# Half-pair products of a chunked RWKV-7 stage, issued alternately to the four quarters of the matmul array

## The chip, the cores and the metric

One core of one Trainium2 chip runs the whole program. The metric is the device time of one execution in microseconds (us). Five engines work beside each other, each through its own list in order, and they wait for one another by semaphores: TensorE (matmuls, PE in the rows, its weight loads PEld), VectorE (DVE), ScalarE (ACT), GpSimd (POOL), and SyncE (SP), which issues transfers.

## The reference

The kernel computes one decoder layer over 512 tokens: a projection, sparse attention, RWKV-7 time mixing over 8 heads of 64 channels, an output projection and a mixture of 32 experts. The change touches the time mixing alone. Cut to what matters:

```
def step(S, inp):
    r_t, w_t, k_t, v_t, kk_t, a_t = inp
    sa = jnp.einsum("bhij,bhj->bhi", S, kk_t)
    S = (S * w_t[:, :, None, :]
         - sa[..., None] * (kk_t * a_t)[:, :, None, :]
         + v_t[..., None] * k_t[:, :, None, :])
    return S, jnp.einsum("bhij,bhj->bhi", S, r_t)
...
_, y = lax.scan(step, jnp.zeros((B, H, N, N), f32), xs)
```

## The kernel before

The scan is rewritten in chunks of 64 tokens (`CH`). Two heads of 64 channels lie on the 128 partitions and make a pair `p` (four pairs), and 512 tokens are 4 tiles `t` of 128, each of two chunks `x`. Within a chunk the removals of the delta rule form a lower triangular 64x64 matrix, which has to be inverted. All of it is float32, and every product of the profile's form 64*64 uses one quarter of the 128x128 array: `rows[0]` or `rows[1]` of its inputs' partitions choose the upper or lower half of the rows, the partitions of its output the left or right half of the columns. One such product leaves two matmul records in the trace, so a group of eight products (four tiles by two chunks) is shown as x16.

`rwkv` works on two pairs at a time (`for pr in two`), so the stretch described here runs twice. For each of the two pairs TensorE does, in this order: transposes by token (`by_token`); `chunk_products` (keys LT, L, AK, each for the half-pairs z = 0 and 1); then five levels b = 2, 4, 8, 16, 32 of the inversion. A level consists, for both pairs, of `turned` (key TT, a transpose by a product with the identity, not at b = 2) and `level_products` (key P), then `level_corrections` (key T), then one `reader` for each pair (keys RK, RB: four products of form 64*128, which use one row half and all columns; none at b = 32). After the levels come a last TT, `known_rows`, `removal`, `removed_rows`, `transitions` (keys MT and RA), `own_outputs`, and `contributions` (key KV, with two accumulated products for each place).

A key is one group of products into one of the eight PSUM banks, used in the order of the list `made`. `begin(key)` waits until the bank's last user was taken, `end` counts the group as done (`up`), and `take` in the engine named in `made` copies it out: ScalarE takes TT, W1, nAt, U and Yv, VectorE masks LT, L, AK (`mask_products`), P (`mask_level`, L1491) and the readers (`mask_reader`, L1485), subtracts T from the inverse (`correct`, L1498), and takes MT, RA and KV (L1520). In the first two pairs VectorE also does one step of the next two pairs' vectors (`vector_step`, L1435 to L1454) after each of the first sixteen corrections (levels 2 to 16).

Which quarters a group uses is set by `side`:

```
def side(z, x, b):
    return rows[x if b == 2 or z == 0 else 1 - x]
```

For z = 0, TT, P and T read row half x and write column half x: the two quarters on the diagonal. For z = 1 they cross over and use the other two, except at b = 2 and in the last TT, where both half-pairs use the diagonal. In MT, RA and KV the index i is the row half and hh the column half, so one group uses two quarters of the same row half.

Of the kernel before, what the change touches and what calls it, by code (L numbers as in the profile page):

```python
# [17 lines left out]
P = 128  # L18
T, D = 512, 1024
# [790 lines left out]
def rwkv(nc, m, A):  # L810
# [139 lines left out]
    with nc.Block() as block:  # L950
# [28 lines left out]
        def _(pe):  # L979
# [39 lines left out]
            def chunk_products(p):  # L1019
                beta, alpha, kappa = a[:, p, :], kk[:, p, :], zr[:, 4 + p, :]  # L1020
                for n, lhs, rhs in (("LT", beta, alpha), ("L", alpha, beta), ("AK", kappa, alpha)):
                    for z in range(2):
                        o = begin((n, p, z))
                        for t, x in chunks:
                            c = tokens(t, x)
                            mm = MM(o[rows[x], cols(t, CH)], lhs[rows[x ^ z], c], rhs[rows[x ^ z], c], start=True, stop=True)
                        end(mm)

            def reader(p, n, hh):
                lhs, rhs, r = (zr[:, 4 + p, :] if n == "RK" else a[:, p, :]), zr[:, p, :], rows[hh]  # L1030
                o = begin((n, p, hh))
                for t in range(NT):
                    mm = MM(o[:, tc[t]], lhs[r, tc[t]], rhs[r, tc[t]], start=True, stop=True)
                end(mm)

            def turned(key, src, to):
                o = begin(key)
                for t, x in chunks:
                    mm = MM(o[to(x), cols(t, CH)], src[rows[x], cols(t, CH)], m.ident_c[rows[x], :],
                            start=True, stop=True)  # L1040
                end(mm)

            def level_products(p, b):
                inv = Tm[p % 2]
                for z in range(2):
                    if b > 2:
                        wait_taken(pe, ("T", p, b // 2, z))
                        turned(("TT", p, b // 2, z), inv[:, z, :], lambda x: side(z, x, b))
                    else:
                        wait_taken(pe, ("L", p, z))  # L1050
                    o = begin(("P", p, b, z))
                    first = firsts(inv[:, z, :], b)
                    for t, x in chunks:
                        mm = MM(o[side(z, x, b), cols(t, HALF // 2)], LT[p % 2][rows[x], z, cols(t, CH)],
                                first[rows[x], t, :, :], start=True, stop=True)
                    end(mm)

            def level_corrections(p, b):
                for z in range(2):
                    wait_taken(pe, ("P", p, b, z))  # L1060
                    if b == 2:
                        pe.wait_ge(tt_ok, p + 1)
                    else:
                        wait_taken(pe, ("TT", p, b // 2, z))
                    o = begin(("T", p, b, z))
                    for t, x in chunks:
                        r = side(z, x, b)
                        mm = MM(o[rows[x], cols(t, HALF // 2)], TT[p % 2][r, z, cols(t, CH)],
                                Pm[p % 2][r, z, cols(t, HALF // 2)], start=True, stop=True)
                    end(mm)  # L1070

            def known_rows(p):
                o = begin(("W1", p))
# [27 lines left out]
            def transitions(p):  # L1101
                wait_taken(pe, ("betT", p))
                wait_taken(pe, ("nAt", p))
                for i in range(2):
                    o = begin(("MT", p, i))
                    for t in range(NT):
                        for hh in range(2):
                            mm = MM(o[rows[hh], cols(t, HD)], nAt[p % 2][rows[i], t, rows[hh]],
                                    betaE_tok[p % 2][rows[i], t, rows[hh]], start=True, stop=True)
                    end(mm)  # L1110
                for hh in range(2):
                    wait_taken(pe, ("RB", p, hh))
                for i in range(2):
                    o = begin(("RA", p, i))
                    for t in range(NT):
                        for hh in range(2):
                            mm = MM(o[rows[hh], cols(t, CH)], nAt[p % 2][rows[i], t, rows[hh]],
                                    RB[p % 2][rows[i], hh, tokens(t, i)], start=True, stop=True)
                    end(mm)

            def own_outputs(p):
                o = begin(("Yv", p))
# [8 lines left out]

            def contributions(p):
                wait_taken(pe, ("kapT", p))
                for i in range(2):
                    o = begin(("KV", p, i))
                    for t in range(NT):
                        for hh in range(2):
                            k = o[rows[hh], cols(t, HD)]
                            MM(k, kapE_tok[p % 2][rows[i], t, rows[hh]], v_tok[p % 2][rows[i], t, rows[hh]], start=True, stop=False)
                            mm = MM(k, betaE_tok[p % 2][rows[i], t, rows[hh]], nU[p % 2][rows[i], t, rows[hh]], start=False, stop=True)  # L1140
                    end(mm)

            for pr in two:
                for p in pr:
                    by_token(p)
                for p in pr:
                    chunk_products(p)
                for n, b in enumerate(LEVELS[1:]):
                    for p in pr:
                        level_products(p, b)  # L1150
                    for p in pr:
                        level_corrections(p, b)
                    for p in pr:
                        for x, i in readers[n:n + 1]:
                            reader(p, x, i)
                for p in pr:
                    for z in range(2):
                        wait_taken(pe, ("T", p, LEVELS[-1], z))
                        turned(("TT", p, LEVELS[-1], z), Tm[p % 2][:, z, :], lambda x: rows[x])
# [235 lines left out]
        def _(dve):  # L1395
# [126 lines left out]
            for pr in two:  # L1522
                ahead = [(p, i) for p in range(pr[1] + 1, min(pr[1] + 3, NP)) for i in range(8)]
                for p in pr:
                    add_bonus(p)
                for p in pr:
                    mask_products(p)
                for n, b in enumerate(LEVELS[1:]):
                    for p in pr:
                        for z in range(2):  # L1530
                            mask_level(p, b, z)
                    for p in pr:
                        for z in range(2):
# [4 lines left out]
                    for p in pr:  # L1538
                        for x, i in readers[n:n + 1]:
                            mask_reader(p, x, i)  # L1540
# [857 lines left out]
```

## Time and profile before

| | |
|---|---|
| time, median of 3 runs | 1663.01 us (1663.0 to 1663.19) |
| the profiled execution's own time | 1663.56 us |
| its span, first to last instruction | 1661.7 us |
| PE busy over the span | 1499.8 us (90%) |
| DVE busy over the span | 1001.4 us (60%) |
| mean granted clock of TensorE | 0.932 of full |

The two passes of the chunked stage lie at about 319 to 395 us and 395 to 463 us of the span; the experts follow later and take most of the time. Times in the rows below are microseconds from the span's start.

### The profile page before, as it was taken

The numbers are of one execution on the slowest core, as the hardware profiler recorded it, in microseconds if no ns is written. First come the engines' busy times: TensorE is split into PE (matmuls) and PEld (weight loads), VectorE is DVE, ScalarE is ACT, GpSimd is POOL, SyncE is SP. The second block draws the span as 40 slices with busy tenths as digits, with TensorE's granted clock in tenths as the row PEclk, the third lists the DMA queues.
The fourth block names the chain that finished last, engine by engine and source line by source line (L and its number), as shares of the span: only waits on it lengthen the run. The fifth ranks groups of instructions, "written<-read, shape, count | busy, mean of one in ns | idle before, by whom it ended". The sixth has DMA issues, their size and how long they took to land. (4 is left out here: it accounts for less than half of the span.)

```text
span 1661.7 us, 26835 instructions
## 1 busy us (share of the span) xinstructions
PE 1499.8 (90%) x10225; PEld 994.5 (60%) x10225; DVE 1001.4 (60%) x1330; ACT 668.1 (40%) x717; POOL 277.9 (17%) x242
## 2 busy tenths in 40 slices
PE   4999988899999459999999999999999999999991
PEld 4887765398955346655655655646646645645650
DVE  3369977784433485656656656656656646745754
ACT  4333344412211253453453544544534534634620
POOL 3001210243001111211211211202202202202110
PEclk8989889689999659999999999999999999999996
DMA  4221200100010359999999999999999999999986
GB/s 133 79 74 51 64 1 8 54 4 3 4 64 24 127 217 354 412 423 420 421 413 422 402 417 418 408 405 420 418 399 421 418 404 418 417 411 417 401 341 262
DMA packets 86194, 455.80 MB, mean 274 GB/s; under 512 B 13413, under 2 KB 27806, under 8 KB 36882
## 3 DMA queue, kind: packets, MB, share of 16 engines
q1 hardware_dynamic: 77808, 437.99, 65.2%
q0 software_dynamic: 7392, 16.79, 2.6%
q8 instruction: 48, 0.79, 0.2%
q10 hardware_dynamic: 930, 0.10, 0.0%
q14 instruction: 16, 0.13, 0.0%
HBM read 447.23 MB, written 16.78 MB: 279 GB/s over the span
## 5 line engine op out<-in xcount | busy, mean ns | idle before, releaser
L2235 DVE TENSOR_TENSOR weights_lo<-weights_raw,weights_hi 128x2048 fp32r<-128x2048 f32 x192 | 430.4, 2288 | 144.9 <-ACT weights_hi L2162 143.2
L2162 ACT ACTIVATE weights_hi<-weights_raw 128x2048 fp32r<-128x2048 f32 x192 | 357.6, 1905 | 42.5 <-DMA weights_raw<-in_exp_w_down 29.7
L2062 PE MATMUL bank<-weights_hi,gathered_parts 128*128 128x512 f32 x1024 | 256.8, 393 | 3.1 <-DVE gathered_parts L2242 3.1
L2082 PE MATMUL bank<-weights_raw,gathered_small 128*64 128x512 f32 x1024 | 230.3, 597 | 0.0
L2062 PEld LDWEIGHTS bank<-weights_hi,gathered_parts 128*128 128x128 f32 x1024 | 192.0, 189 | 52.4 <-issue 9.4
L2004 POOL TENSOR_TENSOR small<-small 128x1 f32<-128x1 f32 x48 | 56.7, 1182 | 821.9 <-DVE out_rows L2331 580.8
L2062 PE MATMUL bank<-weights_hi,activation_parts 128*128 128x512 f32 x512 | 137.4, 412 | 19.7 <-ACT weights_hi L2162 19.4
L2082 PEld LDWEIGHTS bank<-weights_raw,gathered_small 128*64 128x64 f32 x1024 | 69.3, 137 | 129.4 <-issue 125.6
L2062 PE MATMUL bank<-weights_lo,gathered_parts 128*128 128x512 f32 x512 | 137.5, 390 | 0.0
L2062 PEld LDWEIGHTS bank<-weights_hi,activation_parts 128*128 128x128 f32 x512 | 93.8, 193 | 52.8 <-ACT weights_hi L2162 29.3
L2082 PE MATMUL bank<-weights_raw,activation_small 128*64 128x512 f32 x512 | 120.4, 602 | 0.0
L2062 PEld LDWEIGHTS bank<-weights_lo,gathered_parts 128*128 128x128 f32 x512 | 96.7, 189 | 20.3
L2174 ACT ACTIVATE bank<-misc 128x512 f32<-128x512 f32 x32 | 19.3, 602 | 170.5 <-DVE misc L2282 170.5
L2062 PE MATMUL bank<-weights_lo,activation_parts 128*128 128x512 f32 x256 | 76.1, 421 | 5.8 <-DVE weights_lo L2235 5.8
L2282 DVE TENSOR_SCALAR misc<-bank 128x512 f32<-128x512 f32 x32 | 22.0, 688 | 87.9 <-PE bank L2102 87.9
L2299 DVE TENSOR_TENSOR activation_parts<-bank,activation_parts 128x512 fp32r<-128x512 f32 x32 | 22.1, 692 | 86.7 <-ACT activation_parts L2178 86.7
L2082 PEld LDWEIGHTS bank<-weights_raw,activation_small 128*64 128x64 f32 x512 | 32.5, 136 | 57.9 <-issue 57.9
L2062 PEld LDWEIGHTS bank<-weights_lo,activation_parts 128*128 128x128 f32 x256 | 47.7, 197 | 28.6 <-DVE weights_lo L2235 19.8
L389 PE MATMUL bank<-w_in_hi,x_hi 128*128 128x256 f32 x224 | 61.0, 306 | 4.1 <-DVE x_lo L571 4.1
L2178 ACT ACTIVATE activation_parts<-bank 128x512 fp32r<-128x512 f32 x32 | 19.1, 597 | 111.4 <-PE bank L2050 111.4
L564 DVE TENSOR_TENSOR w_in_lo<-ring,w_in_hi 128x2048 fp32r<-128x2048 f32 (+2 forms) x15 | 32.0, 2140 | 49.6 <-ACT w_in_hi L464 49.2
L389 PE MATMUL bank<-w_in_hi,x_lo 128*128 128x256 f32 x224 | 59.4, 298 | 0.0
(455 smaller groups left out, 2235.1 us busy)
## 6 DMA issues: line engine op xcount, KB each, us to landing
weights_raw<-in_exp_w_gu SPq DMA_DIRECT2D x256, 1024.0 KB, 12.6
weights_raw<-in_exp_w_down SPq DMA_DIRECT2D x128, 1024.0 KB, 12.6
ring<-in_w_in SPq DMA_DIRECT2D x13, 1024.0 KB, 5.2
weights_raw<-y_rows SPq DMA_DIRECT2D x16, 512.0 KB, 10.3
w<-in_w_out SPq DMA_DIRECT2D x4, 1024.0 KB, 6.2
h<-in_x SPq DMA_DIRECT2D x4, 512.0 KB, 4.9
xn_rows<-xh SPq DMA_DIRECT2D x4, 512.0 KB, 2.6
out<-h SPq DMA_DIRECT2D x4, 512.0 KB, 5.6
```

The source lines that it names most:

```text
L389: product = lambda x, w, k, **kw: nc.tensor.matmul(o, x[:, k, j * P:(j + 1) * P], w[:, k, :], **kw)
L564: V.tensor_tensor(view(m.win_lo, n), view(m.ring, n), view(m.win_hi, n).bitcast(F32), ALU.subtract).then_inc(lo_ok, 1)
L2004: G.tensor_tensor(m.nmx[:, 1:2], m.eps[:, 0:1], m.eps[:, 0:1], ALU.add).then_inc(turn, 1)
L2062: mm = MM(o[:, :], stationary, w[:, q, c0 + j * 512:c0 + (j + 1) * 512], start=first, stop=False)
L2082: mm = MM(o[SB * i:SB * (i + 1), :], stationary, w[:, 512 * i:512 * (i + 1)], start=first, stop=False)
L2162: C(w_hi[:, s % 4, :], raw8[:, j, :], ACT.Copy).then_inc(hi_ok, 1)
L2174: C(bank[i][:, :], glu[:, i * 512:(i + 1) * 512], ACT.Sigmoid, scale=ALPHA).then_inc(sigA, 1)
L2178: C(actA[0][:, 4 * i:4 * i + 4, :], bank[6 + i][:, :].rearrange("p (k s) -> p k s", k=4), ACT.Copy).then_inc(actA_hi, 1)
L2235: V.tensor_tensor(w_lo[:, s % 4, :], raw8[:, j, :], w_hi[:, s % 4, :].bitcast(F32), ALU.subtract).then_inc(lo_ok, 1)
L2282: V.tensor_scalar(glu[:, half[i]], bank[i][:, :], LIMIT, None, ALU.min).then_inc(gluA, 1)
L2299: V.tensor_tensor(actA[1][:, 4 * i:4 * i + 4, :], bank[6 + i][:, :].rearrange("p (k s) -> p k s", k=4), actA[0][:, 4 * i:4 * i + 4, :].bit ...
```

## The change

The products stay the same, with the same operands and the same banks' sizes; their order changes. Where the kernel issued the eight products of half-pair z = 0 and then those of z = 1, it now opens two banks and issues one product of each in turn (`both_halves`). The TT groups of both half-pairs come ahead of the P groups of both. A reader group of one pair is issued in turn with one of the other pair on the other row half (`i ^ p % 2`), and `four_quarters` does the same to MT, RA and KV over the row halves. A group therefore waits at its start for what both of its halves need, and both halves end together. VectorE's and ScalarE's lists keep their order, but for the index in `mask_reader`.

```diff
-                for z in range(2):
-                    made += [(("TT", p, b // 2, z), "act")] * (b > 2) + [(("P", p, b, z), "dve")]
+                made += [(("TT", p, b // 2, z), "act") for z in range(2)] * (b > 2)
+                made += [(("P", p, b, z), "dve") for z in range(2)]
...
-            for p in pr:
-                made += [((x, p, i), "dve") for x, i in readers[n:n + 1]]
+            made += [((x, p, i ^ p % 2), "dve") for x, i in readers[n:n + 1] for p in pr]
...
+            def both_halves(product):
+
+                for t, x in chunks:
                     for z in range(2):
...
+                        mm = product(z, t, x)
+                        if (t, x) == chunks[-1]:
+                            end(mm)
...
+            def readers_of(pr, n, i):
+                o = [begin((n, p, i ^ p % 2)) for p in pr]
                 for t in range(NT):
...
+                    for p in pr:
+                        lhs, r = (zr[:, 4 + p, :] if n == "RK" else a[:, p, :]), rows[i ^ p % 2]
+                        mm = MM(o[p % 2][:, tc[t]], lhs[r, tc[t]], zr[r, p, tc[t]], start=True, stop=True)
...
+            def turned(p, b, to):
+                for z in range(2):
+                    wait_taken(pe, ("T", p, b, z))
+                o = [begin(("TT", p, b, z)) for z in range(2)]
...
+                o = [begin(("P", p, b, z)) for z in range(2)]
+                first = [firsts(Tm[p % 2][:, z, :], b) for z in range(2)]
...
+            def four_quarters(product):
+
+                for t in range(NT):
+                    for hh in range(2):
+                        for i in range(2):
+                            mm = product(i, t, hh)
```

On TensorE, at the start of level 4 of the first two pairs, the rows stood like this before (`con` holds the identity, `ring` and `w` the buffers of the first and the second pair; a row without a wait that ends in x7 is the rest of its group):

```order
L1039 MATMUL bank1<-con_51,ring_54 64x64 [waits rwkv_taken_by_dve]
L1039 MATMUL bank1<-con_51,ring_54 64x64 x7
L1054 MATMUL bank2<-ring_54 64x32 [waits rwkv_taken_by_dve]
L1054 MATMUL bank2<-ring_54 64x32 x7
L1039 MATMUL bank3<-con_51,ring_54 64x64 [waits rwkv_taken_by_dve]
L1039 MATMUL bank3<-con_51,ring_54 64x64 x7
L1054 MATMUL bank4<-ring_54 64x32 [waits rwkv_taken_by_dve]
L1054 MATMUL bank4<-ring_54 64x32 x7
```

At the same place the changed program has these rows, cut out where TT (L1046 there) ends and P (L1057 there) begins:

```order
L1046 MATMUL bank1<-con_51,ring_54 64x64
L1046 MATMUL bank2<-con_51,ring_54 64x64
L1046 MATMUL bank1<-con_51,ring_54 64x64
L1046 MATMUL bank2<-con_51,ring_54 64x64
L1057 MATMUL bank3<-ring_54 64x32 [waits rwkv_taken_by_dve]
L1057 MATMUL bank4<-ring_54 64x32
L1057 MATMUL bank3<-ring_54 64x32
L1057 MATMUL bank4<-ring_54 64x32
```

TT of both half-pairs now stands ahead of P of both, and the rows go from bank to bank, each bank being one half-pair with its own two quarters.

On TensorE, the readers between level 2 and level 4 stood like this before, one pair's four products after the other's:

```order
L1033 MATMUL bank7<-w_53 128x128 [waits rwkv_taken_by_dve]
L1033 MATMUL bank7<-w_53 128x128 x3
L1033 MATMUL bank0<-w_53 128x128 [waits rwkv_taken_by_dve]
L1033 MATMUL bank0<-w_53 128x128 x3
L1039 MATMUL bank1<-con_51,ring_54 64x64 [waits rwkv_taken_by_dve]
```

In the changed program the two pairs take turns there (the reader's line is L1038):

```order
L1038 MATMUL bank7<-w_53 128x128 [waits rwkv_taken_by_dve]
L1038 MATMUL bank0<-w_53 128x128
L1038 MATMUL bank7<-w_53 128x128
L1038 MATMUL bank0<-w_53 128x128
L1038 MATMUL bank7<-w_53 128x128
L1038 MATMUL bank0<-w_53 128x128
```

Rows of bank 7 (first pair) read one row half and rows of bank 0 (second pair) the other.

## Rows read from the trace of the kernel before

**Rows 1.** Stretches: length, then busy us (count) by engine, PEclk, DMA, GB/s
```profile
333.00:342.00 9.00, 6.79 (x245) 6.27 (x242) 8.80 (x17) 0.60 (x2) 6.94 (x6) 0.87 0.02 5
342.00:350.00 8.00, 8.00 (x99) 7.71 (x96) 6.37 (x15) 0.00 (x0) 7.64 (x6) 0.50 0.01 2
```
**Rows 2.** PE in order of time, level 8 of the second pass: start, us, what
```profile
425.31 0.68 PE L1039 MATMUL bank<-con,ring 64*64 64x64 f32 x16
...
428.24 0.25 PE L1068 MATMUL bank<-ring 64*64 64x32 f32 x2
...
429.62 2.05 PE L1033 MATMUL bank<-w,xh 64*128 64x128 f32 x16
431.60 0.56 PE L1039 MATMUL bank<-con,ring 64*64 64x64 f32 x12
```
**Rows 3.** PE in order of time, known rows of the first pass
```profile
377.10 1.13 PE L1078 MATMUL bank<-misc,ring 64*64 64x64 f32 x32
378.04 1.13 PE L1078 MATMUL bank<-w 64*64 64x64 f32 x32
```
**Rows 4.** PE in order of time, P and T groups of level 4, second pass
```profile
421.94 0.25 PE L1068 MATMUL bank<-ring 64*64 64x32 f32 x2
...
422.02 0.23 PE L1068 MATMUL bank<-ring 64*64 64x32 f32 x2
422.05 0.22 PE L1054 MATMUL bank<-w 64*64 64x32 f32 x2
422.08 0.23 PE L1068 MATMUL bank<-ring 64*64 64x32 f32 x2
```
**Rows 5.** PE in order of time, MT and RA groups of the first pass
```profile
384.49 0.27 PE L1108 MATMUL bank<-w 64*64 64x64 f32 x2
...
385.08 0.27 PE L1117 MATMUL bank<-w 64*64 64x64 f32 x2
```
**Rows 6.** PE in order of time, scores in the attention
```profile
275.19 1.13 PE L699 MATMUL bank<-w 64*128 64x512 f32 x4
```
**Rows 7.** DVE in order of time, first pass, levels 4 to 32
```profile
354.96 0.29 DVE L1498 TENSOR_TENSOR ring<-ring,bank 128x128 f32<-128x128 f32 x1
355.17 0.68 DVE L1447 TENSOR_TENSOR w<-w,xh 128x512 f32<-128x512 f32 x1
...
359.69 0.48 DVE L1491 TENSOR_TENSOR ring<-bank,con 128x128 f32<-128x128 f32 x2
...
361.26 0.29 DVE L1498 TENSOR_TENSOR ring<-ring,bank 128x128 f32<-128x128 f32 x1
...
374.52 0.56 DVE L1498 TENSOR_TENSOR ring<-ring,bank 128x128 f32<-128x128 f32 x2
```
**Rows 8.** DVE in order of time, second pass: the last mask of P
```profile
428.68 0.29 DVE L1491 TENSOR_TENSOR w<-bank,con 128x128 f32<-128x128 f32 x1 [0.44 <-PE bank L1054]
```
**Rows 9.** PE in order of time, second pass: P, T and readers of level 2
```profile
408.84 1.06 PE L1054 MATMUL bank<-w 64*64 64x32 f32 x16 [0.75 <-DVE w L1478]
409.71 1.91 PE L1068 MATMUL bank<-ring 64*64 64x32 f32 x32
411.43 1.90 PE L1068 MATMUL bank<-w 64*64 64x32 f32 x32
413.26 3.78 PE L1033 MATMUL bank<-w 64*128 64x128 f32 x16
416.97 1.12 PE L1039 MATMUL bank<-con,ring 64*64 64x64 f32 x16
```
**Rows 10.** DVE in order of time, KV of the first pass
```profile
393.77 0.43 DVE L1520 COPY w<-bank 128x256 f32<-128x256 f32 x1 [0.38 <-PE bank L1140]
394.57 0.42 DVE L1520 COPY w<-bank 128x256 f32<-128x256 f32 x1 [0.38 <-PE bank L1140]
```
**Rows 11.** Waits of PE's weight loads from 353 to 394: total, times, longest
```profile
PEld bank L1128 <- issue: 1.0, 1, 1.0
PEld bank L1068 <- issue: 0.4, 1, 0.4
```

More of the change, by code:

```diff
@@ L1036, in turned @@
[L1036 to L1041, printed above, removed]
-            def level_products(p, b):
[L1044 to L1049, printed above, removed]
-                        wait_taken(pe, ("L", p, z))
[L1051 to L1056, printed above, removed]
+                    o = [begin((n, p, z)) for z in range(2)]
@@ new lines, in turned @@
+            def turned(p, b, to):
+                for z in range(2):
+                    wait_taken(pe, ("T", p, b, z))
+                o = [begin(("TT", p, b, z)) for z in range(2)]
+                both_halves(lambda z, t, x: MM(o[z][to(z, x), cols(t, CH)], Tm[p % 2][rows[x], z, cols(t, CH)],
+                                               m.ident_c[rows[x], :], start=True, stop=True))
+            def level_products(p, b):
+                if b > 2:
+                    turned(p, b // 2, lambda z, x: side(z, x, b))
+                else:
+                    for z in range(2):
+                        wait_taken(pe, ("L", p, z))
+                o = [begin(("P", p, b, z)) for z in range(2)]
+                first = [firsts(Tm[p % 2][:, z, :], b) for z in range(2)]
+                both_halves(lambda z, t, x: MM(o[z][side(z, x, b), cols(t, HALF // 2)], LT[p % 2][rows[x], z, cols(t, CH)],
+                                               first[z][rows[x], t, :, :], start=True, stop=True))
@@ L1060, in level_corrections @@
                     wait_taken(pe, ("P", p, b, z))
-                    if b == 2:
-                        pe.wait_ge(tt_ok, p + 1)
-                    else:
+                    if b > 2:
                         wait_taken(pe, ("TT", p, b // 2, z))
[L1065 to L1070, printed above, removed]
+                if b == 2:
+                    pe.wait_ge(tt_ok, p + 1)
+                o = [begin(("T", p, b, z)) for z in range(2)]
+                both_halves(lambda z, t, x: MM(o[z][rows[x], cols(t, HALF // 2)], TT[p % 2][side(z, x, b), z, cols(t, CH)],
+                                               Pm[p % 2][side(z, x, b), z, cols(t, HALF // 2)], start=True, stop=True))
             def known_rows(p):
@@ L1103, in transitions @@
                 wait_taken(pe, ("nAt", p))
[L1104 to L1110, printed above, removed]
+                o = [begin(("MT", p, i)) for i in range(2)]
+                four_quarters(lambda i, t, hh: MM(o[i][rows[hh], cols(t, HD)], nAt[p % 2][rows[i], t, rows[hh]],
+                                                  betaE_tok[p % 2][rows[i], t, rows[hh]], start=True, stop=True))
                 for hh in range(2):
                     wait_taken(pe, ("RB", p, hh))
[L1113 to L1119, printed above, removed]
+                q = [begin(("RA", p, i)) for i in range(2)]
+                four_quarters(lambda i, t, hh: MM(q[i][rows[hh], cols(t, CH)], nAt[p % 2][rows[i], t, rows[hh]],
+                                                  RB[p % 2][rows[i], hh, tokens(t, i)], start=True, stop=True))
+            def four_quarters(product):
[3 more added lines that the diff above has]
+                            mm = product(i, t, hh)
+                            if t == NT - 1 and hh == 1:
+                                end(mm)
             def own_outputs(p):
@@ L1133, in contributions, with product @@
                 wait_taken(pe, ("kapT", p))
[L1134 to L1141, printed above, removed]
+                o = [begin(("KV", p, i)) for i in range(2)]
+                def product(i, t, hh):
+                    k = o[i][rows[hh], cols(t, HD)]
+                    MM(k, kapE_tok[p % 2][rows[i], t, rows[hh]], v_tok[p % 2][rows[i], t, rows[hh]], start=True, stop=False)
+                    return MM(k, betaE_tok[p % 2][rows[i], t, rows[hh]], nU[p % 2][rows[i], t, rows[hh]],
+                              start=False, stop=True)
+                four_quarters(product)
             for pr in two:
@@ L1152, in _ @@
                         level_corrections(p, b)
-                    for p in pr:
-                        for x, i in readers[n:n + 1]:
-                            reader(p, x, i)
+                    for x, i in readers[n:n + 1]:
+                        readers_of(pr, x, i)
                 for p in pr:
-                    for z in range(2):
-                        wait_taken(pe, ("T", p, LEVELS[-1], z))
-                        turned(("TT", p, LEVELS[-1], z), Tm[p % 2][:, z, :], lambda x: rows[x])
+                    turned(p, LEVELS[-1], lambda z, x: rows[x])
                 for step in (known_rows, removal, removed_rows, transitions, own_outputs, contributions):
@@ L1537, in _ @@
                             ahead = ahead[1:]
-                    for p in pr:
-                        for x, i in readers[n:n + 1]:
-                            mask_reader(p, x, i)
+                    for x, i in readers[n:n + 1]:
+                        for p in pr:
+                            mask_reader(p, x, i ^ p % 2)
                 for p in pr:
```

14 lines of the change are left out of this document (4 added, 10 removed).

## The prediction, as it was put on record before the changed kernel ran

> **What bounds the kernel now.** I read the granted clock and busy time by stretch first, then the waits of 318 to 465, then TensorE and VectorE in order of time, group by group. Nothing from this stage to the end of the program runs ahead of it: attention is over, and the state scan, the router and the experts come after. A microsecond won here is won at the end.
>
> The stage has three kinds of stretches. While the chunk products are masked, VectorE is busy for 8.80 of 9.00 us [rows 1]: TensorE waits for it. In the levels of the second pass VectorE sits idle ahead of each mask until TensorE has its group ready (0.44 us [rows 8]): TensorE is the bound. In the levels of the first pass VectorE has a vector step after each correction (0.68 us, [rows 7]) and is nearly full.
>
> How TensorE spends a level is the point. In `known_rows` two quarters work at a time for 32 records, which take 378.04 - 377.10 = 0.94 us [rows 3]: 16 steps of 58.5 ns, two records to a step. At the half clock the same 32 records take 411.43 - 409.71 = 1.72 us [rows 9], steps of 107 ns. A group that changes to the other two quarters starts before the last one is through. Where T meets P, T's two records start at 422.02 and 422.08 and P's two between them at 422.05 [rows 4]: four records in a step of 60 ns, so four quarters at work cost the step nothing. But this overlap covers only the last few records of a group. On level 8, TT and P of four half-pairs (32 records each) take 428.24 - 425.31 = 2.93 us [rows 2], 0.73 or 12.5 steps each, where four quarters throughout would need 8.
>
> **The change part by part, at the full clock.** *TT and P.* Now those 2.93 us for 128 records; with four to a step 32 steps, 1.87 us, and 0.05 for the first, unhidden load. *T.* 64 records take 429.62 - 428.24 = 1.38 us with the change of form to the reader. After: 16 steps, 0.94, and 0.14 for that change. *Readers.* 16 records of the wide form from 429.62 to 431.60: 1.98 us, at 0.112 each and 0.19 for the change back. Row halves do work beside each other: four records four times as long, two on each half, take 1.13 us in the attention [rows 6], where one after another at 4 x 0.112 they would take 1.8. After: 8 x 0.112 + 0.19 = 1.09.
>
> New waits: a half-pair's P is no longer masked while the other's is made, as both end together. T of the first pair waits for two masks (0.29 each, 0.2 apart) behind the readers' masks, about 0.13 us; T of the second pair for its own, 0.18. Behind TensorE's wait stand the readers. ScalarE's two TT copies come in a row too, and are done before P is masked. A level of 6.29 us becomes 1.92 + 0.31 + 1.08 + 1.09 = 4.40: **1.9 us less**.
>
> *Second pass.* Level 2 is at the half clock and its half-pairs share the diagonal, so alternating brings nothing there: P of the last pair waited only for one half's mask of L and began the other half early; now both begin where the second did, at 408.84, and 32 records take 1.71 instead of 0.87 [rows 9]: +0.85. Its readers: 413.26 to 416.97 are 3.71 us, 16 x 0.2135 + 0.3; half of the 16 go: -1.7. Level 4: TT and P took 416.97 to 421.94 [rows 4, 9], 4.97 us; 32 steps of 107 are 3.5: -1.45. T, so far at the full clock, then falls into the half: +0.65; its readers -0.9; together -1.7. Levels 8 and 16: -1.9 each. Level 32 has no readers: -1.0. Sum of the levels: +0.85 - 1.7 - 1.7 - 3.8 - 1.0 = -7.35.
>
> *First pass.* Here the chain is VectorE's. From the first correction of level 4 to the first mask of P take 359.69 - 354.96 = 4.73 us [rows 7], all of it work. Then both masks must be done (0.48), T be made (0.47) and end (0.3): 6.0 us for a level, against 361.26 - 354.96 = 6.30. Level 2 loses as above (its first correction comes 1.8 us later) but saves half of its readers and, at the half clock, of TT and P; I get the first correction of level 4 at 353.5, against 354.96. Then two levels bring 12.0 to level 16's end, against 374.52 - 361.26 = 13.26, with 6.0 for the one ahead of them. Together 1.46 + 0.3 + 1.26 = **-3.0**.
>
> *MT and RA.* Two groups (32 records) take 385.08 - 384.49 = 0.59 us [rows 5], eight of them 2.36; 32 steps are 1.87: -0.5 in each pass. *KV.* 0.80 us a group [rows 10], four are 3.2; 128 records in 32 steps and a start 1.92: -1.3 in each pass. In the second pass VectorE's two last copies come in a row: +0.33.
>
> *At nothing:* chunk products, which hide under VectorE's masks [rows 1]; if VectorE were not in the way, 12 pairs of groups at 0.12 would be 1.4 us for each pass. The last TT uses the diagonal for both half-pairs: 16 steps before and after.
>
> Sum: -7.35 - 3.0 - 1.0 - 2.6 + 0.33 = **-13.6 us** on the profiled execution's 1663.56, which stands 0.55 above the median. That is 1649.4 in terms of the median. The half clock could end sooner in the second pass, as the same work comes in less time (up to 1.5 us). I take **1649.0**.
>
> **A rule against it.** MT, RA and KV have their two quarters in the same row half, and their pace is that of groups on the diagonal or better: 0.59 us for 32 records [rows 5], against 0.94 where groups do not overlap [rows 3]. So two quarters of one row half do not get in each other's way. The Trainium skill (TensorE: Matmul & The Clock Gate, Part 3: Packing small matmuls) says that a weight load overlaps with running matmuls only where its row group differs. By that rule four quarters would run as two and the time would be that of rival C. The rows speak against it in the pairs shown; no row has all four for longer than the seam of two groups.
>
> **The rivals.**
> A, *TensorE cannot feed four quarters for long.* Four to a step are 14.6 ns per record; the longest runs quoted here reach 0.59 / 32 = 18.4 ns [rows 5]. If that is the limit, TT and P of a level take 2.36 instead of 1.92, T gains nothing, MT and RA nothing, KV 0.85 for each pass; readers gain all. Second pass -1.2 for each of levels 8 and 16, about -1.0 for levels 2 and 4 and -0.6 for level 32; first pass -2.5; -8 in all: 1655. For: nothing shown is denser for long. Against: the seam [rows 4].
> B, *the clock.* From 342 to 350 TensorE is busy throughout and yet at 1.2 GHz [rows 1], so busy time alone does not lift it. If the shorter bursts keep the levels at that level, a level costs 3.5 + 0.3 + 1.85 + 2.0 = 7.6, against 6.3: levels 8 to 32 lose what level 4 and the end won: 1660 to 1664.
> C, *slower: two quarters of one row half block each other.* Steps hold two records again, and the overlap at the seams is lost: TT and P 3.74, T 2.2, readers 1.1, 7.1 for a level instead of 6.29; level 4 at the half clock +1.8, level 32 +1.6, MT and RA +1.4, KV +0.5 for each pass, +0.33 at the end. About +6 in the second pass and +5 in the first: 1674. It decides from a step of about 90 ns for four records on.
> D, *TensorE waits for its own list.* Gaps of 1.0 and 0.4 us between 353 and 394 end by nothing that the trace shows ("issue") [rows 11]. With records 1.4 times as dense each could be met at every level, 6 to 8 us over both passes: 1656.
>
> **How the numbers follow.** My forecast has 0.74, A 0.10, B 0.08, C 0.05, D 0.03. The range goes from 1643 (the clock rises a stretch earlier in both passes, and the waits of 0.31 are hidden, 16 x 0.2) to 1657, which takes in A and D. Faster by over 0.2% (3.3 us, about what a measurement of this kernel can tell from no change): 0.74 + 0.10 + 0.03 and a third of B, 0.90; same: the rest of B, 0.05; slower: C, 0.05.
>
> **What would show it.** In the profile after: TT, P and T of a level of the second pass within 3.3 us and the level 4.4; records of four groups within each 58 ns; readers of both pairs within 1.0; DVE without idle time in the first pass's levels 4 to 16, at 6.0 a level; KV's copies in pairs. Wrong would be 107 ns steps after 422, or a step well over 60 ns with four quarters.

## The result and the profile after

| | before | changed |
|---|---|---|
| median | 1662.16 us of 20 (1659.61 to 1663.68) | 1658.59 us of 20 (1651.94 to 1662.56) |
| ratio of the two | | 0.9978, 95% interval [0.997, 0.9986] |
| the profiled execution's own time, span | 1663.56, 1661.7 us | 1654.09, 1652.2 us |

Faster, but by 3.6 us where 13.6 were forecast. The profiled execution is one of the quicker of a wide spread. In it the stage (first copy of vT to last copy of KV) takes 133.9 us against 140.4: 6.5 us less. The other 3 us by which its span is shorter lie ahead of the stage and behind it, in work that the change does not touch.

The steps themselves came out as forecast. TensorE (PE) in order of time, T of level 4 to the readers of level 16, second pass; the columns are start, time, engine, line, output, inputs, count, and in brackets the idle time ahead of it with what ended it:

```profile
416.77 0.43 PE L1068 MATMUL bank<-w 64*64 64x32 f32 x16 [0.53 <-issue]
417.13 1.16 PE L1038 MATMUL bank<-w 64*128 64x128 f32 x16
418.23 0.69 PE L1046 MATMUL bank<-con,ring 64*64 64x64 f32 x32
418.74 0.62 PE L1057 MATMUL bank<-ring 64*64 64x32 f32 x32
...
420.58 0.33 PE L1046 MATMUL bank<-con,w 64*64 64x64 f32 x3 [0.70 <-issue]
420.71 0.67 PE L1057 MATMUL bank<-w 64*64 64x32 f32 x32
421.17 0.68 PE L1068 MATMUL bank<-ring 64*64 64x32 f32 x32
422.12 0.67 PE L1068 MATMUL bank<-w 64*64 64x32 f32 x32 [0.27 <-DVE w L1489]
422.71 1.16 PE L1038 MATMUL bank<-w,xh 64*128 64x128 f32 x16
423.81 0.34 PE L1046 MATMUL bank<-con,ring 64*64 64x64 f32 x8
...
428.19 0.65 PE L1068 MATMUL bank<-ring 64*64 64x32 f32 x27 [1.64 <-issue]
...
430.33 0.69 PE L1046 MATMUL bank<-con,ring 64*64 64x64 f32 x32
```

32 records take 0.46 to 0.51 us (TT from 418.23 to 418.74, P from 420.71 to 421.17), where [rows 3] has 0.94. The readers of both pairs take 423.81 - 422.71 = 1.10 us, where [rows 2] has 1.98. But level 8 still lasts 423.81 - 418.23 = 5.58 us and level 16 6.52: TensorE stops inside, at "issue", waiting for nothing the profile shows. Without those two stops (0.70 and 1.64) the levels take 4.9, the forecast's 4.4 and half a microsecond: in level 8, TT and P take 2.24 us without the stop (1.92 forecast), T with its waits 1.54 (1.39). The same in MT and RA ([rows 5] before): 32 records start 0.48 us apart, then 1.50 us of nothing:

```profile
382.22 0.69 PE L1104 MATMUL bank<-w 64*64 64x64 f32 x32
382.70 0.55 PE L1109 MATMUL bank<-w 64*64 64x64 f32 x23
384.75 0.38 PE L1109 MATMUL bank<-w 64*64 64x64 f32 x9 [1.50 <-issue]
```

VectorE (DVE) in order of time: its masks and corrections now wait up to 1.98 us for TensorE ([rows 8]: 0.44), and KV's copies come in pairs, as forecast ([rows 10]).

```profile
390.05 0.75 DVE L1518 COPY w<-bank 128x256 f32<-128x256 f32 x2 [4.15 <-PE bank L1139]
390.98 0.76 DVE L1518 COPY w<-bank 128x256 f32<-128x256 f32 x2 [0.18 <-PE bank L1139]
...
421.42 0.49 DVE L1489 TENSOR_TENSOR w<-bank,con 128x128 f32<-128x128 f32 x2 [1.41 <-PE bank L1057]
...
428.82 0.48 DVE L1496 TENSOR_TENSOR ring<-ring,bank 128x128 f32<-128x128 f32 x2 [1.98 <-PE bank L1068]
```

The waits of PE's weight loads in the whole stage (total us, times, longest), the view of [rows 11] over both passes. These five lines make 11.2 us.

```profile
PEld bank L1068 <- issue: 4.2, 4, 1.8
...
PEld bank L1109 <- issue: 2.4, 2, 1.6
PEld bank L1046 <- issue: 2.3, 7, 0.8
...
PEld bank L1022 <- issue: 1.2, 1, 1.2
PEld bank L1057 <- issue: 1.1, 1, 1.1
```

Before, the same view has five lines of the stage's products ended by "issue", 5.5 us in all:

```profile
PEld bank L1128 <- issue: 2.5, 2, 1.5
...
PEld bank L1039 <- issue: 0.9, 4, 0.3
PEld bank L1026 <- issue: 0.9, 2, 0.5
...
PEld bank L1068 <- issue: 0.8, 2, 0.4
...
PEld bank L1088 <- issue: 0.4, 1, 0.4
```

The last records ahead of the longer stops are 124 apart or twice that (numbers 4077, 4325, 4449 and 4573 of the program, counted from 0). Each record is a weight load and a matmul, so 124 are some 250 instructions; and the instruction queue's packets of 16384 B start 3.5 to 4.1 us apart in the levels of the second pass, where they were 3.8 to 4.7 us apart before. Theory S: **TensorE's instructions arrive no faster than one block per 3.5 to 4 us, about 29 ns a record. Two quarters use them up at just that rate (58.5 ns for two), four quarters at twice the rate, and then stop.**

The granted clock is the second suspect. Before, it stood at half (1.2 GHz) for 13.7 us in each pass from the chunk products on. After, these stretches are 17.1 and 10.2 us, and there are two new ones (length, busy time by engine, PEclk):

```profile
365.50:372.30 6.80, 6.76 (x193) 6.41 (x188) 5.23 (x13) 1.32 (x4) 0.00 (x0) 0.50 0.02 5
...
437.20:440.60 3.40, 3.40 (x72) 3.40 (x68) 0.00 (x0) 1.32 (x4) 0.00 (x0) 0.50 0.02 5
```

### The profile page after: what moved, and what is told of

Same layout as the page of the kernel before. It is cut to its first block and busy times, and to the rows that moved or that the text cites. A ratio compares the mean times of both kernels' runs of the same rounds, so it can differ in the third digit from the quotient of the medians.

```text
span 1652.2 us, 26895 instructions
## 1 busy us (share of the span) xinstructions
PE 1474.5 (89%) x10225; PEld 971.0 (59%) x10225; DVE 998.2 (60%) x1330; ACT 666.1 (40%) x717; POOL 279.1 (17%) x242
## 5 line engine op out<-in xcount | busy, mean ns | idle before, releaser
L2002 POOL TENSOR_TENSOR small<-small 128x1 f32<-128x1 f32 x48 | 60.4, 1258 | 818.8 <-DVE out_rows L2329 579.5
L805 PE MATMUL bank<-w,xt 128*128 128x512 f32 x128 | 58.5, 601 | 0.0
```

Of the source, the lines that this page charges most:

```text
L805: mm = nc.tensor.matmul(out_bank(m, g)[:, :], m.xT[:, k, t * P:(t + 1) * P], m.wo[:, k, half * 512:(half + 1) * 512], start=(k == ks[0]), ...
L2002: G.tensor_tensor(m.nmx[:, 1:2], m.eps[:, 0:1], m.eps[:, 0:1], ALU.add).then_inc(turn, 1)
```

## The experiments

| kernel | median us | ratio to before, 95% interval |
|---|---|---|
| readers (RK, RB) in turn only | 1656.97 | 0.9959 [0.9943, 0.9976] |
| levels (TT, P, T) only | 1665.72 | 1.002 [1.0006, 1.0034] |
| levels and readers | 1659.87 | 0.9981 [0.997, 0.9991] |
| MT, RA, KV only | 1661.58 | 0.9992 [0.9982, 1.0002] |
| changed, wide transposes | 1653.57 | 0.9949 [0.9931, 0.9967] |
| ... and level 2 by half-pairs | 1654.26 | 0.9945 [0.9924, 0.9965] |
| ... and chunk products by half-pairs | 1651.01 | 0.9922 [0.9907, 0.9937] |
| ... and the idle time filled | 1644.4 | 0.9887 [0.9871, 0.9903] |
| the same without the wide transposes | 1654.28 | 0.9946 [0.9932, 0.9959] |
| before, idle time filled | 1654.35 | 0.9949 [0.993, 0.9968] |
| readers in turn, idle time filled | 1649.82 | 0.9917 [0.9898, 0.9936] |
| changed, idle time filled | 1657.46 | 0.9961 [0.9945, 0.9978] |

Lengths in the profiled executions, second pass, us, from one VectorE or ScalarE copy to the next (vT: its first copy; T2: the first correction of level 2, and so on):

| | vT to T2 | T2 to T4 | T4 to T8 | T8 to T16 | T16 to T32 | T32 to MT | MT to end |
|---|---|---|---|---|---|---|---|
| before | 15.60 | 11.83 | 6.30 | 6.30 | 7.09 | 9.13 | 11.21 |
| changed | 17.32 | 6.71 | 6.19 | 6.92 | 5.55 | 11.82 | 8.86 |
| readers only | 15.59 | 8.86 | 5.57 | 5.45 | 6.97 | 11.55 | 11.00 |
| levels only | 17.30 | 9.33 | 8.23 | 8.69 | 5.56 | 10.78 | 11.17 |
| wide, level 2 by half-pairs | 16.48 | 7.98 | 4.86 | 4.96 | 4.86 | 9.16 | 10.04 |
| that, chunk by half-pairs, filled | 15.47 | 5.37 | 4.81 | 5.04 | 4.86 | 10.47 | 9.44 |
| the same, not wide | 15.48 | 5.13 | 8.00 | 7.21 | 5.73 | 11.85 | 9.38 |

**The supply by itself.** Four bursts of products that wait for nothing, put into the changed kernel between the passes:

```diff
+                for n in range(128):
+                    for hh in range(2):
+                        for i in range(2):
+                            MM(b[i][rows[hh], cols(n % 4, 64)], ident[rows[i], rows[hh]], ident[rows[i], rows[hh]], ...)
```

The other three: rows and columns both `hh` (two quarters); 64 rounds with 128 columns; 128 rounds with 32 columns.

> The changed kernel, with a burst of 512 64x64 products of the constant identity put between the two passes, two quarters of the array at a time as the kernel before issued them (no wait inside the burst, their results are overwritten). Theory S (TensorE's instructions come in blocks of 256, that is some 125 to 128 products, and one block per 3.7 to 4.1 us is all that arrives, as in the trace of the changed kernel): 512 products are four blocks, 14 to 16 us, about 30 ns a product. Rival E (only the engine's steps count, 58.5 ns for two quarters): 256 steps, 15.0 us. Both agree here; this is the yardstick for the next one.

> The same 512 products of the identity, issued so that four quarters are served in turn. Theory S: still four blocks of instructions, 12 to 15 us (the first block or so may be there already), with gaps of about 1.9 us after each 125 products or so that end 1.2 to 1.4 us after a fetch of 16384 B has landed. Rival E: 128 steps of 58.5 ns, 7.5 us, without gaps. Rival Q (four quarters cannot be kept going for long, the steps lengthen): 7.5 to 15 us, but as longer steps, not as gaps.

> 256 products of 128 columns in place of 512 of 64, four quarters in turn: the same multiplications with half the instructions. Theory S: two blocks, so the engine's own 64 steps of about 112 ns set the time: 7.2 to 8 us with next to no gaps. Rival E: 7.2 us. Rival Q: as long as the 512 products of 64 columns took. S and E differ in that S has this burst take about half the time of the 512 and E has both equal.

> 512 products of 32 columns, four quarters in turn: half the multiplications of the burst of 64 columns with as many instructions. Theory S: the same 12 to 15 us as with 64 columns, as only the number of instructions counts. Rival E: about half of that burst, since each step is shorter (some 30 ns): 3.8 us. Rival Q: about half of that burst.

A float32 product is two records, which the expectations left out: 512 products are 1024 records and eight blocks, and the times named there double for every theory. PE in order of time, two quarters:

```profile
392.60 1.66 PE L1149 MATMUL bank<-con 64*64 64x64 f32 x49
394.67 5.53 PE L1149 MATMUL bank<-con 64*64 64x64 f32 x183 [0.40 <-issue]
```

One stop, then a steady pace to the end, 29 ns a record: 1024 records in 30.7 us. Four quarters, 64 columns:

```profile
389.89 0.91 PE L1149 MATMUL bank<-con 64*64 64x64 f32 x48
391.69 2.09 PE L1149 MATMUL bank<-con 64*64 64x64 f32 x128 [0.89 <-issue]
395.42 2.09 PE L1149 MATMUL bank<-con 64*64 64x64 f32 x128 [1.64 <-issue]
398.88 2.09 PE L1149 MATMUL bank<-con 64*64 64x64 f32 x128 [1.36 <-issue]
```

Exactly 128 records, first start to last start 1.87 us (14.7 ns each: the array does serve four quarters, for as long as it has instructions), then a stop; eight stops of 1.1 to 2.1 us from start to start; in all 28.6 us, 2 us less than two quarters need. Four quarters, 32 columns: half the work, the same time (28.8 us). 128 columns and half the records: half the time (15.5 us) with nearly no stop.

```profile
394.25 2.06 PE L1149 MATMUL bank<-con 64*64 64x32 f32 x128 [1.46 <-issue]
```
```profile
392.61 9.65 PE L1149 MATMUL bank<-con 64*64 64x128 f32 x328 [0.22 <-issue]
```

With 64 and with 32 columns only the number of instructions sets the time: S, and neither E nor Q. (With 128 columns S and E give the same time, as named.) The packets show where a block's time goes (four-quarter burst of 64 columns, from the trace's records, us):

```
packet of 16384 B from .. to    last start ahead of the stop    next start
392.73 .. 393.85                393.57                          395.42
396.45 .. 397.43                397.30                          398.88
399.99 .. 400.92                400.75                          402.33
```

Over the eight blocks, the next packet starts 1.0 to 1.2 us after TensorE has begun a block; it takes 0.9 to 1.4 us; 1.3 to 1.6 us after its end the block is used. So there is one block under way at a time, and its round trip, 3.45 to 4.0 us, is the price of 128 records. The Trainium skill (Runtime: NRT & Kernel Launch, Instruction fetch mechanics) says that instructions come in 16 KiB blocks of 256, the next fetched while the current one runs, and that crossing a block's end is mostly hidden. The trace agrees on the size; at two quarters the crossing is hidden, and at four it shows in full.

**The parts alone.** Each is the kernel before with one part of the change's diff.

> The kernel before with only MT, RA and KV issued by four quarters. By the terms of the forecast (rival E here: only the engine's steps count) 0.5 + 1.3 us in each pass, 3.6 us less than before: ratio 0.9978. By theory S (one block of 256 instructions, 128 records, per 3.6 to 3.75 us is all that arrives; bursts of four quarters only run into the end of a block) the stretch from the last transposition to KV, some 510 records or four blocks, stays as long as it was: ratio 0.9995 to 1.0005, with new stops of 1 to 2 us inside MT, RA or KV.

No gain that can be told from none (0.9992, up to 1.0002), where the forecast's terms gave 0.9978: S, as far as the interval reaches.

> The kernel before with only the levels' products (TT, P, T and the last TT) issued alternately. By the terms of the forecast about 10.3 us less than before: ratio 0.9938. By theory S a level of 208 records takes 1.63 blocks, 5.9 to 6.2 us, against the 6.3 to 7.1 us it took: 0 to 4 us less, ratio 0.9975 to 1.0, about what the whole change gave, with the stops at every 125 to 128 records.

Slower, which neither theory had. From 319 to 462 us the clock stands at half for 62.9 us in its profile, against 37.8 before; two of the stretches:

```profile
409.20:422.90 13.70, 12.18 (x236) 11.92 (x236) 5.77 (x17) 0.97 (x4) 11.02 (x8) 0.50 0.01 3
426.30:440.00 13.70, 13.70 (x350) 13.19 (x349) 4.97 (x14) 2.61 (x8) 0.00 (x0) 0.50 0.01 2
```

Its twelve executions run from 1661.73 us (mean clock 0.937) to 1673.66 (0.924), with a mean clock of 0.930 over all, against 0.934 for the kernel before in the same set. So S alone is not enough: this order also sees less of the full clock, and its slow executions are those with the lowest clock.

> The kernel before with only RK and RB of the two pairs issued in turn from the two row halves. TensorE's own work falls from 1.75 us to 0.9 us a level (16 records of 112 ns). Rival E (the engine's steps count): 0.85 us in each of eight levels, up to 7 us less, ratio 0.996 to 0.997. Theory S (a level of 208 records is 1.63 blocks of instructions, and a block comes every 3.6 to 3.75 us at best, so 5.9 to 6.2 us whatever the engine does, where it took 6.3): 0 to 0.4 us a level, 0 to 3 us less, ratio 0.998 to 1.0.

The gain of rival E (0.996 to 0.997), outside S's range, and nearly twice that of the whole change. S's bound was too tight: at full clock the levels take 5.45 to 5.57 us, 208 records at 3.4 us per 128; I had reckoned with 3.6. My reading, which no run tests by itself: the supply had run ahead while the clock was at half, where two quarters need only 128 records per 7 us, and the bill comes behind the levels: T32 to MT is 2.4 us longer than before, with stops from T of level 16 on:

```profile
426.69 0.60 PE L1069 MATMUL bank<-ring 64*64 64x32 f32 x20
428.03 0.30 PE L1069 MATMUL bank<-ring 64*64 64x32 f32 x5 [0.74 <-issue]
```

What the second pass keeps is the 3.0 us of T2 to T4 (11.83 to 8.86). Half of the readers' steps at the half clock are 1.7 of them by the forecast's term; the stretch at half clock is also shorter, 10.2 us in place of 13.7. The first pass is alike (11.38 to 8.80; 6.8 us at half clock in place of 13.7), and the executions have a mean clock of 0.937 against 0.934 before. So part of this gain may be the clock's.

> The changed kernel with the chunk products and MT, RA and KV as before; the levels and RK, RB by the new order. The levels alone were 3 us slower than before (ratio 1.002), the whole change 3.6 us faster. Theory S with the clock (a level at half clock costs two quarters 58 ns a record and four quarters 29, which is what the supply gives; RK and RB one after the other cost 218 ns each there): with RK and RB paired the levels' loss turns into most of the gain of the whole change: ratio 0.997 to 0.9995. Rival (the gain comes from the chunk products or from MT, RA and KV): no gain, ratio 1.0 to 1.002.

As S with the clock had it. By the medians the parts add: readers -6.7 us, levels +3.7, both -3.8; MT to KV -0.5; what is left for the chunk products, +0.8, is inside the scatter.

**Fewer instructions in place.** TT of level 4 to 32 by 128 x 128 transposes; VectorE's correction then takes tiles of one parity, and `four_of` names the quarter by parity and chunk half:

```diff
-                    turned(p, b // 2, lambda z, x: side(z, x, b))
+                    turned_wide(p, b // 2)
...
+                for z in range(2):
+                    for pair in range(NT // 2):
+                        mm = nc.tensor.transpose(o[z][:, cols(pair, P)], Tm[p % 2][:, z, cols(pair, P)], ident)
+                    end(mm)
```

> The changed kernel with the transposed inverses of levels 4 to 32 made by transposes of 128 x 128 in place of 64 x 64: 16 records a level of two pairs where there were 64, everything else as many as before, P and T still by four quarters (their halves of the array are given by the token tile's parity and the half of the chunk in place of z). TensorE's own work grows: 8 transposes of 109 ns, 0.87 us a level, where the 64 records take 0.94 us at two quarters and 0.47 us at four. Rival E: 0.4 us more a level than the changed kernel, so 0 to 3 us slower than it, near the time before. Theory S: 160 records a level in place of 208, 1.25 blocks or 4.6 to 4.8 us in place of 6.2 to 6.9: 5 us less in the second pass, 1 to 3 us less in the first (where VectorE needs 6.0 us a level), so 6 to 8 us less than the changed kernel and 9 to 12 us less than before: ratio to before 0.993 to 0.9945.

> The kernel of the wide transposes, with the products of level 2 (P and T, all on the diagonal quarters) by half-pairs one after the other as before, so that VectorE gets the first half 0.4 us sooner. By the forecast's own term for level 2 this gives back 0.85 us a pass, 1.7 us in all. By theory S level 2 stands just behind a wait of TensorE in which the next block has come in, so it is not held by the supply, and the same 0.5 to 1.7 us come back: ratio to the wide transposes 0.999 to 0.9997. A rival: VectorE has its masks of the chunk products to do, so nothing is gained: ratio 1.0.

S again, if a little short of its range: 0.9949, with more work for TensorE. At full clock (here the kernel with level 2 by half-pairs, second pass) level 8 has no stop at "issue" any more and takes 421.17 - 416.31 = 4.86 us:

```profile
416.31 0.66 PE L1065 MATMUL bank<-con,ring 128*128 128x128 f32 x4
416.90 0.67 PE L1087 MATMUL bank<-ring 64*64 64x32 f32 x32
...
418.57 0.66 PE L1103 MATMUL bank<-ring 64*64 64x32 f32 x32
419.48 0.67 PE L1103 MATMUL bank<-w 64*64 64x32 f32 x32 [0.25 <-DVE w L1525]
420.08 1.16 PE L1038 MATMUL bank<-w,xh 64*128 64x128 f32 x16
421.17 0.66 PE L1065 MATMUL bank<-con,ring 128*128 128x128 f32 x4
```

Level 2 by half-pairs gives 0.84 us back in each pass (vT to T2: 17.32 to 16.48), the size of the forecast's term; in the whole time it is inside the scatter.

**The clock.** Chunk products by half-pairs, and then three products of constants where TensorE waits:

```diff
+                if b == 2 and p % 2:
+                    for _ in range(3):
+                        MM(o[0][:, :], ident, m.con[:, 0:512], start=True, stop=True)
+                    for z in range(2):
+                        wait_taken(pe, ("L", p, z))
```

(C in these expectations is the theory of the clock, not the prediction's rival C.)

> The kernel of the wide transposes with level 2 by half-pairs, and with LT, L and AK by half-pairs too as before. The stretch from vT to the first correction was 15.6 us before, 17.3 us in the changed kernel and 16.5 us with level 2 by half-pairs; with the chunk products by half-pairs VectorE gets its first masks 0.4 us sooner and TensorE's bank waits fall apart. Theory: 15.6 to 15.9 us, 0.6 to 0.9 us less in each pass, ratio to before 0.0005 to 0.001 under that of the level 2 kernel (0.9935 to 0.994 if that was 0.9945). Rival (VectorE has its masks of one half-pair while the other is made anyway): 16.5 us as before, no difference.

vT to T2 stayed at 16.48, so the rival has that step; whether the 3 us in the median are real the intervals leave open (they overlap).

> The same kernel, with three products of 128 x 128 x 512 of constants (six records, 2.6 us at full clock, results overwritten) in each pass where TensorE waits 2.7 us for VectorE's masks of the second pair's L, ahead of level 2. Theory C (the half-clock stretch that begins there comes from TensorE's idle time and costs level 2 to 4 some 3 us a pass, 7.98 us in place of 4.86): fewer or shorter half-clock stretches between 400 and 412 us, the step from level 2 to level 4 at 5 to 6.5 us, 2 to 6 us less in all. Rival (the fall is settled by what was idle earlier, or its cost is not in the levels): the stretches stay, no difference, or up to 2.5 us a pass slower where the three products run at half clock (5.2 us).

6.6 us less, the fastest kernel of all, more than C asked. The same work in both, from the first mask of P of level 2 to the first correction of level 4 in the second pass (length, busy PE, PEld, DVE, ACT, POOL, PEclk, ...), first without the three products, then with them:

```profile
405.82:415.94 10.12, 10.09 (x212) 9.22 (x209) 4.46 (x16) 1.41 (x4) 9.12 (x7) 0.62 0.02 4
```
```profile
398.75:405.44 6.69, 6.67 (x212) 6.02 (x208) 4.29 (x15) 1.32 (x4) 6.33 (x6) 1.00 0.02 6
```

212 records in 6.69 us in place of 10.12. From 319 to 462 us, 7.9 us at half clock are left, of 46.7.

> The kernel before with two products of 128 x 128 x 512 of constants (1.7 us at full clock, overwritten) in each pass where TensorE waits for the masks of the second pair's L ahead of level 2. Theory C (the half-clock stretches of 13.7 us that begin there, in which level 2 to 4 takes 11.4 to 11.8 us in place of 6.3, come from this idle time): both stretches go or shrink, 4 to 11 us less than before, ratio 0.9935 to 0.9975. Rival: the clock falls all the same, ratio 1.0 to 1.001.

> The kernel before with RK and RB of the two pairs paired and the same two products. If the gains add (RK and RB alone: ratio 0.9959): 0.4 to 0.5 us a level more than in the kernel before with the two products: ratio to before 0.989 to 0.993. Theory S: levels at 5.5 to 5.6 us (208 records at 3.45 us per 128) with stops of 0.4 to 1.7 us at ends of blocks behind them.

> The changed kernel with three such products (2.6 us at full clock, where it waits 2.7 us) at the same place. Theory S (at full clock four quarters gain nothing beyond RK and RB, as the blocks of instructions come no faster): levels at 5.6 to 6.2 us with stops at the ends of blocks, the time within 2 us of the kernel with RK and RB paired and the products in it: ratio to before 0.989 to 0.993. Rival C (the supply matters little, the clock took what is missing): levels at 4.4 to 4.8 us, 5 to 7 us less than that kernel: ratio 0.985 to 0.989.

The first two as C had it. The third fits neither: 7.6 us slower than the readers with their products, 3 us slower than the kernel before with its own. The clock had fallen at 402.3, ahead of the three products, behind a wait of 2.2 us for a bank that chunk products in turn had left; they took 5.2 us in place of 2.8 (rows: here, and in the fastest kernel):

```profile
404.23 5.23 PE L1058 MATMUL bank<-con 128*128 128x512 f32 x6
```
```profile
395.67 2.84 PE L1087 MATMUL bank<-con 128*128 128x512 f32 x6
```

So the test did not hold the clock, and a last kernel was to: the fastest one with TT by 64 x 64 products again, 208 records a level against 160.

> The kernel of the wide transposes with chunk products and level 2 by half-pairs and the three products, but with TT by 64 x 64 products over four quarters as in the changed kernel: 208 records a level in place of 160, and 0.4 us less of TensorE's own work a level. That kernel took 1644.4 us (ratio 0.9887), with levels of 4.8 to 5.0 us in the second pass. Theory S: levels of 5.5 to 6.2 us at full clock with stops of 1 to 2 us at ends of blocks; over six such levels and the last TT behind them 4 to 9 us more than that kernel: ratio to before 0.991 to 0.994. Rival (with the clock up, four quarters give the forecast's 4.4 us a level and the supply does not matter): 0 to 3 us less than that kernel: ratio 0.987 to 0.989.

9.9 us slower than with the wide transposes, a little over S's range. It did not hold the clock throughout either. In the second pass the clock was full up to the levels; then come the stops, and with each of the three longest ones a stretch of 3.4 us at half clock, begun 0.2 and 1.3 us behind the stop's end and, the last, 0.1 us ahead of it, at 414.7, 428.4 and 435.2:

```profile
414.49 0.72 PE L1085 MATMUL bank<-w 64*64 64x32 f32 x22 [1.27 <-issue]
...
427.15 0.67 PE L1085 MATMUL bank<-ring 64*64 64x32 f32 x32 [1.83 <-issue]
...
435.32 0.95 PE L1085 MATMUL bank<-w 64*64 64x32 f32 x25 [1.33 <-issue]
```
```profile
414.70:418.10 3.40, 3.40 (x73) 3.11 (x69) 1.34 (x4) 0.00 (x0) 1.06 (x1) 0.50 0.02 5
428.40:431.80 3.40, 3.40 (x80) 3.18 (x83) 1.70 (x4) 0.49 (x2) 0.00 (x0) 0.50 0.02 5
```

The stretch between those two decides: T8 to T16 (420.6 to 427.9) ran at full clock and took 7.21 us, with stops of 0.62 and 1.83, against 5.04 with the wide transposes. So the rival, that with the clock up the supply does not matter, is out. How the 9.9 us divide is open: the executions' mean clock is lower too, 0.937 against 0.941.

## Why the prediction was wrong, point by point

- **Where it failed: "a level of 6.29 us becomes 1.92 + 0.31 + 1.08 + 1.09 = 4.40".** Its terms were right or a little low: TT to P 0.46 to 0.51 us for 32 records, readers 1.10, half a microsecond too little in all. The sum lacked a term, TensorE's stops for its instructions: 0.70 and 1.64 us in levels 8 and 16 of the second pass, and 0.53 just ahead of them. T4 to T8 and T8 to T16 took 6.19 and 6.92 us by VectorE's corrections, so the -1.9 for each became -0.1 and +0.6.
- **Rival D named the missing term, under-rated.** Its price, "6 to 8 us over both passes", is near the 5.7 us by which the stops grew (5.5 to 11.2), and its 1656 near the 1658.59, in part by luck, as the clock has a hand in that time too. It got 0.03, as [rows 11] showed two short gaps only. What was not done was to divide: 32 records in 0.94 us [rows 3] are 29 ns a record, and the instruction packets of the trace before came at about that pace: 3.6 to 4.7 us in the dense stretches of its stage, for a block of 128 records, are 28 to 37 ns each. A change that doubles the pace needed that row checked as a bound, not as a gap.
- **Rival B had a part.** The clock did not stay low through the levels, but there are new stretches (6.8 and 3.4 us), and the levels alone came out slower than before, with 62.9 us at half clock. The changed kernel's twenty executions have a mean clock of 0.931, the kernel before 0.934 to 0.935 in the sets of the experiments. An estimate from these numbers: 0.003 to 0.004 of 1660 us, 5 to 7 us, is the most that this can have cost. No run tells how the missing 10 us divide between the stops and the clock.
- **A and C fell.** 128 records in 1.87 us with two of four quarters in one row half, neighbouring products on different row halves: no step lengthens, and nothing blocks. The Trainium skill (TensorE: Matmul & The Clock Gate, Part 3: Packing small matmuls) says that a weight load overlaps only where its row group differs. Read as in the prediction, four quarters running as two at 29 ns a record, it does not agree with this.
- **First pass, -3.0.** Level 4 to 8 took 6.38 us and 8 to 16 took 6.88, not 6.0: VectorE waits for TensorE there after all. Up to T4 the forecast held: T2 to T4 gained 3.2 us and vT to T2 lost 1.8, together -1.4 against -1.46.
- **Second pass, ends.** T2 to T4 gained 5.1 us, more than forecast: the readers 1.7 as forecast (410.63 to 412.64, 2.01 us in place of 3.71), but TT and P of level 4 2.6 in place of 1.45 (412.64 to 415.00, 2.36 us in place of 4.97). At the half clock a step of four quarters takes 107 ns, 27 ns a record, about what the supply can give, and the clock came back at 413.3. Behind the levels T32 to MT lost 2.7 us, unforeseen, with a stop of 1.20 us and the 3.4 us at half clock from 437.2. MT to the end gained 2.35 us in the second pass and 1.2 in the first, against 1.5 and 1.8.
- **What won in the end** was the term for the readers: alone -6.7 us, of which the clock may have a part. Their records are long (16 in 1.10 us, 69 ns each), so the supply keeps up. The rest of the change gave about half of it back.

What stays open: what exactly brings the clock down. In the last kernel's second pass its stretches stand beside the three longest stops. But in the changed kernel the stops that end at 428.19 and 432.31 (1.64 and 1.04 us) have none near them, and the burst of four quarters had eight stops and kept the full clock (length, PE, PEld, PEclk, ...), so a stop alone does not do it; and no run here took the stops away and left all else.

```profile
389.80:418.30 28.50, 16.98 (x1024) 15.82 (x1024) 1.00 0.02 5
```

## What to carry to other kernels

Count instructions as well as steps: here 128 records cost some 3.4 to 4.0 us to bring, however small they are, and records under about 29 ns each gain little by being packed closer (28.6 us in place of 30.7 for 1024). Fewer and larger instructions did more (48 records a level less: 10 us, part of it perhaps the clock's, with more work for the engine). Where an engine's clock can fall, filling its idle time ahead of a dense stretch can be worth more than the stretch's own order: two or three throw-away products a pass took 6.6 to 9 us off where they came ahead of the fall, and 1 to 3 us where they came behind it (1.1 by the medians, 2.8 by the ratios).

## What the runs showed of the hardware that was not expected

- In the burst of four quarters a block of instructions has a round trip of 3.45 to 4.0 us, of which the packet itself is 0.9 to 1.4, and only one is under way at a time.
- Records of four quarters start 14.7 ns apart with 64 columns and 14.5 with 32: half the columns do not shrink the step.
- The executions of one kernel scatter by up to 14 us, the slowest at the lowest mean clock (1644.79 at 0.937 and 1658.46 at 0.926, wide transposes with level 2 by half-pairs), where the kernel before scatters by 4 to 10.
